# A fused add-and-reduce in block one's attention, and a narrower gate product in block two's mLSTM

## The chip, the cores and the metric

The kernel runs on one core of a Trainium2 chip. A core has a matrix engine (TensorE, PE in the profile, with PEld for its weight loads), a vector engine (VectorE, DVE), a scalar engine (ScalarE, ACT), GpSimd (POOL, all but unused here) and SyncE (SP), which here only issues DMAs. Each engine works through its own list of instructions in order, and they wait for one another through semaphores. The metric is the device time in microseconds (us) of one execution. All arithmetic is in float32.

## What is computed

The reference runs two transformer blocks on a sequence of 256 rows of width 1024. Cut to what the change touches, the first block's attention has heads of this form (the moba, selected, window and differential heads):

```python
s = einsum(q, k) * scale + bias[distance]     # bias includes the causal mask
m = max(s); e = exp(s - m); p = e / sum(e)
out = p @ v
```

and the second block begins with an mLSTM mixer over 512 rows (256 of context, 256 of sequence):

```python
x_m = h @ w_up                                # 1024 -> 2048
x_c = silu(dwconv(x_m))
v     = x_m @ w_v                             # 2048 -> 2048, four heads of 512
gates = x_c @ w_gates + b_gates               # 2 directions x (4 input + 4 forget gates)
li, lf = gates[:4], log_sigmoid(gates[4:])    # then running sums and maxima over time
```

## The kernel before

Dense products take float32 operands that are split into a high and a low part. ACT writes the high part (a rounding copy), DVE writes the low part (the difference), and PE adds three products (high*high, high*low, low*high). `weights_to` splits a ring slot of weights (lines 1408 and 1911), `feed_to(q)` splits the input chunks up to chunk q (lines 1432 and 1936); both engines have a function of each name, and PE's `linear` (lines 848 and 853) waits for `slot_done` and `x_done`. There is room for two weight slots and, for inputs 512 wide, for two input chunks. So the split of chunk q waits until PE has finished chunk q-2. The order of all this on each engine is the order in which the code is written.

In block one's attention the 28 head units run in pairs, p = 0 to 13, in each of two layers (`NP`, `UNITS`). Of the 56 units 40 take the long softmax: pairs 0, 1, 5, 6 and 8 to 13 of each layer. Pairs 2 and 3 are stick-breaking heads, pairs 4 and 7 compressed ones. For a pair PE writes the scores into a PSUM bank (`scores`, lines 1044 to 1048). DVE's `logits` scales them and adds the bias (line 2069, 384 columns: 128 for the first 128 query rows, 256 for the second) and takes two negated maxima (lines 2071 and 2072). ACT's `softmax_exp` takes two exponentials with their sums (lines 1516 and 1517, each followed by a read of the accumulator). DVE divides (lines 2131 to 2144). PE transposes (lines 1113 and 1117), ACT copies the transposes out of PSUM (lines 1554 and 1556), PE multiplies by the values (lines 1139 to 1148). In PE's order the scores of pair p come ahead of the transposes of pair p-2; in DVE's order the logits of pair p come ahead of the division of pair p-1. In pairs 2 to 10, and after the last ones, PE also does one unit of another product (`ada_unit`, line 978), whose 32-column stationary operand goes to four column groups of the array in turn. The bias tables are made once, in layer 0, by 24 reversed copies on DVE between the split inputs of a projection (lines 2018 and 2019).

Block two begins with four up-projections `m_up`, of which the convolution (ACT lines 1646 and 1665, DVE lines 2203 and 2205) and the silu (ACT line 1669) follow one group behind. Then come on PE the gate product (line 1201: 16 products of a 128x128 stationary block, of which only 16 columns are not zero, with 512 columns of x_c), all 16 chunks of the first value head `m_v` 0 (line 853, 12 products a chunk) and four transposes of gate rows (line 1211). DVE meanwhile adds the gate biases (lines 2236, 2237), and works out the gate rows with scans (lines 2251 to 2255), between which it splits the chunks of `m_v` 0.

Of the kernel before, what the change touches and what calls it, by code (L numbers as in the profile page):

```python
# [19 lines left out]
P = 128  # L20
F32 = mybir.dt.float32
ALU = mybir.AluOpType
# [8 lines left out]
DEPTH = 2  # L31
EPS = 1e-6
NEG = -1e30
HD = 64
CMP_N = 15
# [21 lines left out]
MH = 4  # L57
MK = 16
AH = 8
A_SCALE = 192 ** -0.5  # L60
# [226 lines left out]
def ticket_plan():  # L287
# [53 lines left out]
    for i in range(4):  # L341
        n.add(("m_up", i), 4)
    n.add("m_gates")
    n.add("m_aT")
    for h in range(MH):
# [83 lines left out]
def build(nc, tokens, stream, side, params, params1, consts, onehot, out, scratch):  # L429
    with ExitStack() as ctx:  # L430
# [383 lines left out]
        def _(pe):  # L814
# [377 lines left out]
            for i in range(1, 4):  # L1192
                linear(G("m_up", i))
            n = N("m_gates")
            pe.wait_ge(gates_full, 16)
            wd = gate_weights.rearrange("p (k n) -> p k n", k=MK)
            if n >= BANKS:
                pe.wait_ge(bank_free[n % BANKS], n // BANKS)
            for k in range(MK):
                pe.wait_ge(silu_ready, seen(silu_ready))  # L1200
                ins = mm(ps(n), wd[:, k, :], xc[:, k, :], start=(k == 0), stop=(k == MK - 1))  # L1201
            ins.then_inc(bank_full[n % BANKS], 1)

            linear(G("m_v", 0))

# [172 lines left out]
        def _(act_):  # L1378
# [97 lines left out]
            for l in range(DEPTH):  # L1476
# [35 lines left out]
                def softmax_exp(i):  # L1512

                    s = sbuf[:, i % 6, :]
                    act_.wait_ge(logits_ready, seen(logits_ready))
                    do(s[:, 0:128], s[:, 0:128], ACT.Exp, bias=st[:, i, 0:1], accum_out=st[:, i, 2:3])
                    do(s[:, 128:384], s[:, 128:384], ACT.Exp, bias=st[:, i, 1:2], accum_out=st[:, i, 3:4]).then_inc(exp_ready, 1)

# [129 lines left out]
            for i in range(5):  # L1648
                if i < 4:
                    nxt = G("m_up", i)  # L1650
                for k in range(KD):
                    if i < 4:
                        feed_to(nxt.q0 + k)
                    if i:
                        for p in range(4):
                            if k != (1 + p if i < 4 else 1 + p // 2):
                                continue
                            j = 4 * (i - 1) + p
                            n = N(("m_up", i - 1), p)
                            act_.wait_ge(bank_full[n % BANKS], n // BANKS + 1)  # L1660
                            if j >= 4:

                                act_.wait_ge(silu_ready, j - 3)
                            centre_tap(mqk[:, j % 4, :], n, T2, par_at("mconv_w", 3 * j, 3), par_at("mconv_b", j))
                            do(xm[:, j, :], ps(n), ACT.Copy).then_inc(bank_free[n % BANKS], 1)  # L1665
                    if i and 0 <= k - (3 if i < 4 else 2) < 4:
                        j = 4 * (i - 1) + k - (3 if i < 4 else 2)
# [8 lines left out]
            exp_ln_tables()  # L1676
            feed_to(G("m_v", 0).q0 + 1)
            act_.wait_ge(bank_free[N("m_gates") % BANKS], N("m_gates") // BANKS + 1)

# [5 lines left out]

            feed_to(G("m_v", 0).q0 + 9)

# [207 lines left out]
        def _(dve):  # L1895
# [99 lines left out]
            for l in range(DEPTH):  # L1995
# [16 lines left out]
                if l == 0:  # L2012
# [3 lines left out]
                    for b in range(12):  # L2016
                        feed_to(first + 2 + b // 2)
                        v.tensor_copy(bias[:, b, 0:128], hankel[:, b, 0:128][:, ::-1])
                        v.tensor_copy(bias[:, b, 128:384], hankel[:, b, ::-1])
                    for q in range(2):  # L2020
# [32 lines left out]
                def logits(p):  # L2053

                    for i in (2 * p, 2 * p + 1):
# [12 lines left out]
                        else:  # L2068
                            stt(s, ps(n, 0, 384), scale, bias[:, u["bias"], :], ALU.mult, ALU.add).then_inc(bank_free[n % BANKS], 1)  # L2069
                            dve.wait_ge(bank_free[n % BANKS], n // BANKS + 1)  # L2070
                            v.tensor_reduce(st[:, i, 0:1], s[:, 0:128], AX, ALU.max, negate=True)
                            v.tensor_reduce(st[:, i, 1:2], s[:, 128:384], AX, ALU.max, negate=True
                                            ).then_inc(logits_ready, 1)

# [142 lines left out]
            for i in range(5):  # L2217
                if i < 4:
                    nxt = G("m_up", i)
                for k in range(KD):  # L2220
                    if i < 4:
                        feed_to(nxt.q0 + k)
                    p = k - (2 if i < 4 else 1)
                    if i and 0 <= p < 4:
# [7 lines left out]

            feed_to(G("m_v", 0).q0 + 1)
            n = N("m_gates")
            dve.wait_ge(bank_full[n % BANKS], n // BANKS + 1)
# [411 lines left out]
def pack_stream(x):  # L2647
# [46 lines left out]
    for i in range(4):  # L2694
        group(("m_up", i), a[:, T2 * i:T2 * (i + 1)])
    gates = np.zeros((MK * P, P), np.float32)
    for z in range(2):
        for g in range(2):
            gates[:, 64 * g + 32 * z:64 * g + 32 * z + MH] = np.asarray(x["m_w_gates_2"])[0, z, :, g * MH:(g + 1) * MH]
    put(DEPTH * SIDE_W, gates, s=side)  # L2700
    wv, wqk, wog = (np.asarray(x[k][0]) for k in ("m_w_v_2", "m_w_qk_2", "m_w_og_2"))
# [42 lines left out]
```

## Time and profile before

| what | value |
|---|---|
| time, median of 3 runs | 2231.39 us (2231.14 to 2231.97) |
| the profiled execution | 2232.09 us, of which its span is 2230.3 us |
| mean granted TensorE clock | 0.996 of full speed |
| PE busy | 2157.2 us, 97% of the span |
| DVE busy | 1342.1 us, 60% |
| ACT busy | 1182.3 us, 53% |

The span runs from the first to the last instruction that the profiler recorded; 1.8 us of the profiled execution lie around it. "Busy" is the union of an engine's instructions. Since PE is busy for nearly all of the span, only two things can shorten it: less work on PE, or fewer and shorter gaps in it.

### The profile page before, as it was taken

Reading aid. Unit: us, or ns where it says so; the run is one execution under the profiler, and the core shown is the slowest. Engines: PE = TensorE matmul, PEld = TensorE weight load, DVE = VectorE, ACT = ScalarE, POOL = GpSimd, SP = SyncE. Lnnn points to the kernel's source line nnn. Section 1 sums busy time; section 2 is a strip of 40 time slices with the busy share of each in tenths; the row PEclk is TensorE's granted clock in tenths of the full one; section 3 lists DMA queues with packets and bytes.
Section 4 is the critical chain, followed back from the end, with each engine's and each line's share of the span. In section 5 each row is a group of like instructions: output and inputs, shape, how many; then the busy total and the mean of one; then the engine's idle time right before and its main releaser. Section 6 shows DMA issues by size and latency. Waiting matters only on the chain.

```text
span 2230.3 us, 33370 instructions
## 1 busy us (share of the span) xinstructions
PE 2157.2 (97%) x13416; PEld 1800.8 (81%) x13416; DVE 1342.1 (60%) x2219; ACT 1182.3 (53%) x2000; POOL 0.2 (0%) x4
## 2 busy tenths in 40 slices
PE   8989999989999999999999999999999998999998
PEld 8769999859999768887677677868888876679998
DVE  5776645785665665445665665366666346656764
ACT  4665545575554754444434343366655336547764
POOL 0000000000000000000000000000000000000000
PEclk9999999999999999999999999999999999999999
DMA  8735665754574222222122123414222322224542
GB/s 311 283 140 181 229 233 182 281 195 146 182 300 155 110 76 94 95 95 95 57 76 76 57 76 125 158 57 170 97 98 103 137 76 95 80 85 146 182 170 95
DMA packets 45719, 312.27 MB, mean 140 GB/s; under 512 B 4951, under 2 KB 7255, under 8 KB 8580
## 3 DMA queue, kind: packets, MB, share of 16 engines
q1 hardware_dynamic: 45572, 310.20, 38.8%
q8 instruction: 106, 1.74, 0.3%
q14 instruction: 41, 0.34, 0.0%
HBM read 309.11 MB, written 1.07 MB: 139 GB/s over the span
## 4 chain that ended last, share of the span: by engine, by line
PE 83%; DVE 9%; ACT 5%; issue 1%; DMA 0%; ACTq 0%; DVEq 0%; SPq 0%
PE bank L848 63%; PE bank L853 8%; DVE ws L1911 2%; ACT ws L1408 2%; PE bank L1268 2%; DVE xs L1936 1%; PE bank L1239 1%; DVE hT L2069 1%; PE bank L978 1%; PE bank L1356 1%; PE bank L1201 1%; PE bank L1335 1%; DVE arena L2345 1%; ACT xs L1432 1%; PE bank L871 1%
## 5 line engine op out<-in xcount | busy, mean ns | idle before, releaser
L848 PE MATMUL bank<-xs,ws 128*128 128x256 f32 (+1 forms) x9600 | 1553.6, 323 | 23.6 <-DVE xs L1936 14.3
L848 PEld LDWEIGHTS bank<-xs,ws 128*128 128x128 f32 x9600 | 1386.6, 190 | 191.5 <-DVE xs L1936 28.7
L1911 DVE TENSOR_TENSOR ws<-ring,ws 128x1024 fp32r<-128x1024 f32 x462 | 545.5, 1222 | 269.1 <-ACT ws L1408 268.9
L1408 ACT ACTIVATE ws<-ring 128x1024 fp32r<-128x1024 f32 x462 | 462.8, 1049 | 281.5 <-PE bank L848 271.7
L1936 DVE TENSOR_TENSOR xs<-arena,xs 128x512 fp32r<-128x512 f32 (+1 forms) x286 | 162.3, 582 | 297.4 <-ACT xs L1432 296.0
L1432 ACT ACTIVATE xs<-arena 128x512 fp32r<-128x512 f32 (+1 forms) x286 | 148.9, 538 | 325.7 <-PE bank L848 220.8
L853 PE MATMUL bank<-ws,xs 128*128 128x512 f32 (+1 forms) x1008 | 229.5, 387 | 4.0 <-DVE xs L1936 2.9
L1936 DVE TENSOR_TENSOR xs<-hT,xs 128x512 fp32r<-128x512 f32 (+1 forms) x216 | 133.5, 620 | 153.1 <-ACT xs L1432 152.9
L1432 ACT ACTIVATE xs<-hT 128x512 fp32r<-128x512 f32 (+1 forms) x216 | 122.9, 572 | 193.3 <-PE bank L848 184.4
L853 PEld LDWEIGHTS bank<-ws,xs 128*128 128x128 f32 x1008 | 187.2, 188 | 44.4 <-DVE xs L1936 5.1
L1933 DVE SCALAR_TENSOR_TENSOR xs<-xT,par,xs 128x256 fp32r<-128x256 f32 x112 | 51.2, 480 | 11.9 <-ACT xs L1430 11.9
L1430 ACT ACTIVATE xs<-xT,par 128x256 fp32r<-128x256 f32 x112 | 51.8, 495 | 7.3 <-DVE xT L1951 7.3
L978 PE MATMUL bank<-arena,cs 128*32 128x256 f32 x768 | 49.9, 391 | 0.0
L1442 ACT ACTIVATE arena<-xT 128x512 f32<-128x512 f32 (+1 forms) x52 | 28.5, 563 | 36.2 <-DVE xT L2398 26.6
L1646 ACT ACTIVATE arena<-bank,par 128x512 f32<-128x512 f32 (+1 forms) x60 | 41.5, 691 | 10.3 <-PE bank L848 10.3
L1268 PE MATMUL bank<-arena 128*128 128x512 f32 (+1 forms) x128 | 42.7, 488 | 0.1
L2203 DVE SCALAR_TENSOR_TENSOR arena<-arena,par 128x510 f32<-128x510 f32 (+1 forms) x60 | 38.8, 647 | 3.8 <-ACT arena L1665 3.8
L2205 DVE SCALAR_TENSOR_TENSOR arena<-arena,par 128x510 f32<-128x510 f32 (+1 forms) x60 | 39.2, 653 | 2.1
L1268 PEld LDWEIGHTS bank<-arena 128*128 128x128 f32 x128 | 24.1, 190 | 18.3 <-issue 15.3
L978 PEld LDWEIGHTS bank<-arena,cs 128*32 128x32 f32 x768 | 21.7, 110 | 18.3 <-issue 6.9
L1117 PE MATMUL bank<-con,hT 128*128 128x128 f32 x144 | 23.1, 291 | 7.2 <-DVE hT L2144 4.6
L2398 DVE SCALAR_TENSOR_TENSOR xT<-bank,mod,xT 128x256 f32<-128x256 f32 x48 | 20.4, 479 | 15.1 <-PE bank L873 15.1
(266 smaller groups left out, 1363.7 us busy)
## 6 DMA issues: line engine op xcount, KB each, us to landing
ring<-in_stream SPq DMA_DIRECT2D x232, 1024.0 KB, 4.8
arena<-in_side SPq DMA_DIRECT2D x57, 1024.0 KB, 6.9
arena<-bias_vectors SPq DMA_DIRECT2D x1, 1536.0 KB, 9.0
hT<-in_tokens SPq DMA_DIRECT2D x1, 1024.0 KB, 5.2
arena<-in_tokens SPq DMA_DIRECT2D x1, 1024.0 KB, 13.0
out<-arena SPq DMA_DIRECT2D x2, 512.0 KB, 3.5
arena<-in_params SPq DMA_DIRECT2D x1, 918.0 KB, 8.5
arena<-bias_vectors SPq DMA_DIRECT2D x1, 706.0 KB, 10.6
```

The source lines that it names most:

```text
L848: ins = mm(ps(n, c, c + g.T), a[wi][:, p * P:(p + 1) * P], x[xi], start=first, stop=last)
L853: ins = mm(ps(n, 0, width), x[xi][:, (p // nh) * P:(p // nh + 1) * P], a[wi][:, (p % nh) * 512:(p % nh) * 512 + width], start=first, stop= ...
L978: ins = mm(bank[n % BANKS][c:c + 32, 0:T], cs[:, k, 2 * ADA_B - 2 - 2 * u:2 * ADA_B + 30 - 2 * u], wd[:, k, :], start=(u == 0 and k < 4), ...
L1268: ins = mm(ps(n, T_AT[st_], T2), mv[:, st_, h * T2 + e * P:h * T2 + (e + 1) * P], mP[:, 0, OFF[st_]:OFF[st_] + T2 - T_AT[st_]], start=(st_ ...
L1408: do(ws[:, i % 2, 0, c], ring[:, w % R, c], ACT.Copy).then_inc(w_high, 2 // halves_in)
L1430: do(split_x(q, 0), source(g, k), ACT.Identity, scale=par_at(g.gain, k)).then_inc(x_high, 1)
L1432: do(split_x(q, 0), source(g, k), ACT.Copy).then_inc(x_high, 1)
L1646: return do(dst, ps(n, 0, cols), ACT.Identity, scale=w[:, 1:2], bias=b)
L1911: ins = v.tensor_tensor(ws[:, i % 2, 1, c], ring[:, w % R, c], ws[:, i % 2, 0, c].bitcast(F32), ALU.subtract)
L1933: stt(split_x(q, 1), source(g, k), par_at(g.gain, k), split_x(q, 0).bitcast(F32), ALU.mult, ALU.subtract).then_inc(x_done, 1)
L1936: v.tensor_tensor(split_x(q, 1), source(g, k), split_x(q, 0).bitcast(F32), ALU.subtract).then_inc(x_done, 1)
L2205: stt(d3[:, :, 0:T - 1], s3[:, :, 1:T], w[:, 2:3], d3[:, :, 0:T - 1], ALU.mult, ALU.add).then_inc(conv_ready, 1)
```

## The change

In block one: the scaled addition and the two maxima become two fused instructions (`tensor_tensor_reduce`), one for 128 and one for 256 columns. Each adds the bias to the scores, multiplies by minus the scale, writes the result and also gives its minimum. The bias table is therefore multiplied by 1/scale where it is made, the exponential takes the scale -1, and ACT waits for the release of the scores' bank in place of `logits_ready`.

In block two: the gate product has a 128x32 stationary operand, and its 16 products go to the four column groups in turn, so that four partial sums lie in the four row groups of the bank. ACT copies the bank to SBUF, and one more product (`m_grows`) with a 0/1 matrix adds the four parts and spreads the rows. PE does chunks 0 to 2 of `m_v` 0 ahead of the gate product, chunk 3 between it and `m_grows`, and the others behind. ACT and DVE split chunks 0 to 2 within the last round of the convolution (k = 0, 2, 4), chunks 3 and 4 and the second weight slot behind it, and the other chunks six places further on between the scans. The gate weights are packed differently on the host, in the same slot; their DMA stays the same.

```diff
+GATES_AT = 3
...
@@ PE
             for i in range(1, 4):
                 linear(G("m_up", i))
+            linear(G("m_v", 0), 0, GATES_AT)
             n = N("m_gates")
             pe.wait_ge(gates_full, 16)
-            wd = gate_weights.rearrange("p (k n) -> p k n", k=MK)
+            wd = gate_weights[:, 0:32 * MK].rearrange("p (k n) -> p k n", k=MK)
...
             for k in range(MK):
                 pe.wait_ge(silu_ready, seen(silu_ready))
-                ins = mm(ps(n), wd[:, k, :], xc[:, k, :], start=(k == 0), stop=(k == MK - 1))
+                c = 32 * (k % 4)
+                ins = mm(bank[n % BANKS][c:c + 32, :], wd[:, k, :], xc[:, k, :], start=(k < 4), stop=(k >= MK - 4))
             ins.then_inc(bank_full[n % BANKS], 1)
-            linear(G("m_v", 0))
+            linear(G("m_v", 0), GATES_AT, GATES_AT + 1)
+            pe.wait_ge(bank_free[n % BANKS], n // BANKS + 1)
+            n = N("m_grows")
+            pe.wait_ge(bank_free[n % BANKS], n // BANKS)
+            mm(ps(n), gate_weights[:, 32 * MK:32 * MK + P], grow[:, 5, :], start=True, stop=True).then_inc(bank_full[n % BANKS], 1)
+            linear(G("m_v", 0), GATES_AT + 1)
@@ ACT, block one
-                    act_.wait_ge(logits_ready, seen(logits_ready))
-                    do(s[:, 0:128], s[:, 0:128], ACT.Exp, bias=st[:, i, 0:1], accum_out=st[:, i, 2:3])
+                    act_.wait_ge(bank_free[n % BANKS], n // BANKS + 1)
+                    do(s[:, 0:128], s[:, 0:128], ACT.Exp, bias=st[:, i, 0:1], scale=-1.0, accum_out=st[:, i, 2:3])
...
@@ ACT, block two
+                    if i == 4 and k in (0, 2, 4):
+                        feed_to(G("m_v", 0).q0 + k // 2, False)
...
             exp_ln_tables()
-            feed_to(G("m_v", 0).q0 + 1)
-            act_.wait_ge(bank_free[N("m_gates") % BANKS], N("m_gates") // BANKS + 1)
+            feed_to(G("m_v", 0).q0 + 3)
+            weights_to(G("m_v", 0).s0 + 1)
+            feed_to(G("m_v", 0).q0 + 4)
+            n = N("m_gates")
+            act_.wait_ge(bank_full[n % BANKS], n // BANKS + 1)
+            do(grow[:, 5, :], ps(n), ACT.Copy).then_inc(bank_free[n % BANKS], 1)
+            feed_to(G("m_v", 0).q0 + 5)
+            act_.wait_ge(bank_free[N("m_grows") % BANKS], N("m_grows") // BANKS + 1)
@@ DVE, block one
-                        v.tensor_copy(bias[:, b, 128:384], hankel[:, b, ::-1])
+                        v.tensor_scalar(bias[:, b, 128:384], hankel[:, b, ::-1], unscale, None, ALU.mult)
...
-                            stt(s, ps(n, 0, 384), scale, bias[:, u["bias"], :], ALU.mult, ALU.add).then_inc(bank_free[n % BANKS], 1)
-                            dve.wait_ge(bank_free[n % BANKS], n // BANKS + 1)
-                            v.tensor_reduce(st[:, i, 0:1], s[:, 0:128], AX, ALU.max, negate=True)
-                            v.tensor_reduce(st[:, i, 1:2], s[:, 128:384], AX, ALU.max, negate=True
-                                            ).then_inc(logits_ready, 1)
+                            added = bias[:, u["bias"], :]
+                            v.tensor_tensor_reduce(s[:, 0:128], ps(n, 0, 128), added[:, 0:128], -scale, LARGE, ALU.add, ALU.min,
+                                                   st[:, i, 0:1])
+                            v.tensor_tensor_reduce(s[:, 128:384], ps(n, 128, 384), added[:, 128:384], -scale, LARGE, ALU.add, ALU.min,
+                                                   st[:, i, 1:2]).then_inc(bank_free[n % BANKS], 1)
@@ DVE, block two
+                    elif k in (0, 2, 4):
+                        feed_to(G("m_v", 0).q0 + k // 2, False)
...
-            feed_to(G("m_v", 0).q0 + 1)
-            n = N("m_gates")
+            feed_to(G("m_v", 0).q0 + 3)
+            weights_to(G("m_v", 0).s0 + 1)
+            feed_to(G("m_v", 0).q0 + 4)
+            n = N("m_grows")
             dve.wait_ge(bank_full[n % BANKS], n // BANKS + 1)
...
             v.tensor_scalar(grow[64:128, 2, :], grow[64:128, 0, :], 0.0, None, ALU.min).then_inc(dve_own, 1)
+            feed_to(G("m_v", 0).q0 + 6)
             dve.wait_ge(dve_own, own(dve_own))
-            feed_to(G("m_v", 0).q0)
             dve.wait_ge(lng_ready, seen(lng_ready))
...
-            q = G("m_v", 0).q0
+            q = G("m_v", 0).q0 + 6
```

## Rows read from the trace of the kernel before

**Rows 1.** The page's first lines: span, and PE's busy time.

```profile
span 2230.3 us, 33370 instructions
PE 2157.2 (97%) x13416; PEld 1800.8 (81%) x13416; DVE 1342.1 (60%) x2219; ACT 1182.3 (53%) x2000; POOL 0.2 (0%) x4
```

**Rows 2.** Timeline of DVE, layer 0, pair 10: start us, us, engine, line [idle before].

```profile
128.44 0.55 DVE L2069 SCALAR_TENSOR_TENSOR hT<-bank,arena 128x384 f32<-128x384 f32 x1
129.03 0.29 DVE L2071 TENSOR_REDUCE arena<-hT 128x1 f32<-128x128 f32 x1
129.23 0.41 DVE L2072 TENSOR_REDUCE arena<-hT 128x1 f32<-128x256 f32 x1
129.56 0.55 DVE L2069 SCALAR_TENSOR_TENSOR hT<-bank,arena 128x384 f32<-128x384 f32 x1
...
132.00 0.55 DVE L2069 SCALAR_TENSOR_TENSOR hT<-bank,arena 128x384 f32<-128x384 f32 x1
```

**Rows 3.** Groups by line and shape, 64 to 150: xcount | busy, mean ns | idle before, releaser.

```profile
L1516 ACT ACTIVATION_READ_ACCUMULATOR hT<-hT,arena 128x1 f32 x20 | 3.7, 187 | 0.0
...
L2111 DVE TENSOR_TENSOR_SCAN arena<-arena 128x256 f32<-128x256 f32 x4 | 2.7, 665 | 0.0
...
L2111 DVE TENSOR_TENSOR_SCAN arena<-arena 128x128 f32<-128x128 f32 x4 | 1.7, 417 | 0.0
```

**Rows 4.** Groups by line, 64 to 150 (layer 0): PE's transposes.

```profile
L1117 PE MATMUL bank<-con,hT 128*128 128x128 f32 x72 | 11.7, 293 | 3.2 <-DVE hT L2144 1.9 <-ACT hT L1582 1.3
...
L1113 PE MATMUL bank<-con,hT 128*16 128x128 f32 x8 | 1.3, 274 | 0.7 <-DVE hT L2144 0.7
```

**Rows 5.** Groups by line, 432 to 505 (layer 1): the same transposes.

```profile
L1117 PE MATMUL bank<-con,hT 128*128 128x128 f32 x72 | 11.5, 288 | 4.0 <-DVE hT L2144 2.7 <-ACT hT L1582 1.3
```

**Rows 6.** Timeline of PE: pair 12 of layer 0, pair 0 of layer 1.

```profile
142.00 1.01 PE L1117 MATMUL bank<-con,hT 128*128 128x128 f32 x6 [0.81 <-DVE hT L2144]
...
446.52 1.00 PE L1117 MATMUL bank<-con,hT 128*128 128x128 f32 x6 [0.83 <-DVE hT L2144]
```

**Rows 7.** Timeline of ACT, end of layer 0: pair 13's first exponential, pair 12's copies.

```profile
140.20 0.40 ACT L1516 ACTIVATE hT<-hT,arena 128x128 f32<-128x128 f32 x1
...
142.59 0.95 ACT L1556 ACTIVATE hT<-bank 128x384 f32<-128x384 f32 x2
```

**Rows 8.** Groups by line, 40 to 64, where the bias tables are made: PE.

```profile
L848 PE MATMUL bank<-xs,ws 128*128 128x256 f32 x198 | 23.9, 283 | 0.0
```

**Rows 9.** Chain that ended last, 804 to 871: start us, us, engine, line, records.

```profile
804.77 5.73 PE bank L848 x24
...
810.50 13.75 PE bank L1201 x32
...
831.44 5.75 PE bank L853 x24
...
842.75 27.49 PE bank L853 x120
870.24 0.41 PE bank L1211 x4
```

**Rows 10.** The same chain elsewhere: 32-column products on four column groups.

```profile
118.30 1.00 PE bank L978 x16
...
1456.15 1.11 PE bank L881 x8
```

**Rows 11.** Timeline of ACT and DVE behind the last up-projection.

```profile
812.60 0.63 ACT L1665 ACTIVATE arena<-bank 128x512 f32<-128x512 f32 x1
...
814.92 0.75 DVE L2205 SCALAR_TENSOR_TENSOR arena<-arena,par 128x510 f32<-128x510 f32 x1
...
816.35 1.28 ACT L1385 ACT_TABLE_LOAD   x1
```

**Rows 12.** Groups by line, 804 to 875: splitting an input chunk on DVE and ACT.

```profile
L1936 DVE TENSOR_TENSOR xs<-arena,xs 128x512 fp32r<-128x512 f32 x18 | 12.4, 692 | 21.3 <-ACT xs L1432 21.1
...
L1432 ACT ACTIVATE xs<-arena 128x512 fp32r<-128x512 f32 x18 | 11.2, 629 | 24.7 <-PE bank L853 24.7
```

More of the change, by code:

```diff
@@ L33 @@
 NEG = -1e30
+LARGE = 3e38
 HD = 64
@@ L343, in ticket_plan @@
     n.add("m_gates")
+    n.add("m_grows")
     n.add("m_aT")
@@ L1193, in _ @@
                 linear(G("m_up", i))
+            linear(G("m_v", 0), 0, GATES_AT)
             n = N("m_gates")
             pe.wait_ge(gates_full, 16)
-            wd = gate_weights.rearrange("p (k n) -> p k n", k=MK)
-            if n >= BANKS:
-                pe.wait_ge(bank_free[n % BANKS], n // BANKS)
+            wd = gate_weights[:, 0:32 * MK].rearrange("p (k n) -> p k n", k=MK)
+            pe.wait_ge(bank_free[n % BANKS], n // BANKS)
             for k in range(MK):
                 pe.wait_ge(silu_ready, seen(silu_ready))
-                ins = mm(ps(n), wd[:, k, :], xc[:, k, :], start=(k == 0), stop=(k == MK - 1))
+                c = 32 * (k % 4)
+                ins = mm(bank[n % BANKS][c:c + 32, :], wd[:, k, :], xc[:, k, :], start=(k < 4), stop=(k >= MK - 4))
             ins.then_inc(bank_full[n % BANKS], 1)
-            linear(G("m_v", 0))
+            linear(G("m_v", 0), GATES_AT, GATES_AT + 1)
+            pe.wait_ge(bank_free[n % BANKS], n // BANKS + 1)
+            n = N("m_grows")
+            pe.wait_ge(bank_free[n % BANKS], n // BANKS)
+            mm(ps(n), gate_weights[:, 32 * MK:32 * MK + P], grow[:, 5, :], start=True, stop=True).then_inc(bank_full[n % BANKS], 1)
+            linear(G("m_v", 0), GATES_AT + 1)
             pe.wait_ge(rows_ready, seen(rows_ready))
@@ L1512, in softmax_exp @@
                 def softmax_exp(i):
-                    s = sbuf[:, i % 6, :]
-                    act_.wait_ge(logits_ready, seen(logits_ready))
-                    do(s[:, 0:128], s[:, 0:128], ACT.Exp, bias=st[:, i, 0:1], accum_out=st[:, i, 2:3])
-                    do(s[:, 128:384], s[:, 128:384], ACT.Exp, bias=st[:, i, 1:2], accum_out=st[:, i, 3:4]).then_inc(exp_ready, 1)
+                    s, n = sbuf[:, i % 6, :], N(("S", l, i))
+                    act_.wait_ge(bank_free[n % BANKS], n // BANKS + 1)
+                    do(s[:, 0:128], s[:, 0:128], ACT.Exp, bias=st[:, i, 0:1], scale=-1.0, accum_out=st[:, i, 2:3])
+                    do(s[:, 128:384], s[:, 128:384], ACT.Exp, bias=st[:, i, 1:2], scale=-1.0, accum_out=st[:, i, 3:4]).then_inc(exp_ready, 1)
                 for i in range(2):
@@ L1684, in _ @@
             do(grow[64:128, 1, :], grow[64:128, 1, :], ACT.Ln, bias=one[64:128, :]).then_inc(lng_ready, 1)
-            feed_to(G("m_v", 0).q0 + 9)
+            feed_to(G("m_v", 0).q0 + 12)
             act_.wait_ge(rows_ready, seen(rows_ready))
@@ L2017, in _ @@
                         feed_to(first + 2 + b // 2)
-                        v.tensor_copy(bias[:, b, 0:128], hankel[:, b, 0:128][:, ::-1])
-                        v.tensor_copy(bias[:, b, 128:384], hankel[:, b, ::-1])
+                        unscale = math.sqrt(HD if b < 8 else HD // 2)
+                        v.tensor_scalar(bias[:, b, 0:128], hankel[:, b, 0:128][:, ::-1], unscale, None, ALU.mult)
+                        v.tensor_scalar(bias[:, b, 128:384], hankel[:, b, ::-1], unscale, None, ALU.mult)
                     for q in range(2):
@@ L2695, in pack_stream @@
         group(("m_up", i), a[:, T2 * i:T2 * (i + 1)])
-    gates = np.zeros((MK * P, P), np.float32)
+    gates, spread = np.zeros((MK * P, 32), np.float32), np.zeros((32, P), np.float32)
     for z in range(2):
         for g in range(2):
-            gates[:, 64 * g + 32 * z:64 * g + 32 * z + MH] = np.asarray(x["m_w_gates_2"])[0, z, :, g * MH:(g + 1) * MH]
-    put(DEPTH * SIDE_W, gates, s=side)
+            at = MH * (2 * g + z)
+            gates[:, at:at + MH] = np.asarray(x["m_w_gates_2"])[0, z, :, g * MH:(g + 1) * MH]
+            spread[at:at + MH, 64 * g + 32 * z:64 * g + 32 * z + MH] = np.eye(MH)
+    gates = gates.reshape(MK, P, 32).transpose(1, 0, 2).reshape(P, 32 * MK)
+    side[DEPTH * SIDE_W, :, 0:32 * MK + P] = np.concatenate([gates, np.tile(spread, (4, 1))], 1)
     wv, wqk, wog = (np.asarray(x[k][0]) for k in ("m_w_v_2", "m_w_qk_2", "m_w_og_2"))
```

## The prediction

> **What bounds the kernel now.** I read the page first: PE is busy for 97% of the span [rows 1], so nothing counts but work that leaves PE and gaps that close in it. Both places of the change are then read by who ends PE's gaps. In the attention that is DVE: with no wait of its own it goes from one pair's logits to the next pair's in 3.56 us (128.44 to 132.00), and the two units' logits take 2 x 1.12 us of that [rows 2]. PE's transposes idle until the division on DVE is done: 1.9 + 0.7 us in layer 0 [rows 4], 2.7 us in layer 1 [rows 5], to which I add the same 0.7 us of its compressed pairs, since these run alike. That is 6.0 us of gaps with DVE's name on them. The other 1.3 us in each layer end on ACT, in the stick-breaking pairs, which the change doesn't touch. In block two the chain of waits is PE itself: 13.75 us of gate product, then sixteen chunks [rows 9].
>
> **The fused logits.** Removed for each of the 40 units: one addition, which with the wait behind it holds DVE for 0.59 us (128.44 to 129.03), and two reductions of 0.20 and 0.33 us (to 129.23, to 129.56), 1.12 us in all [rows 2]. Added: two instructions of 128 and 256 columns that read, write and carry a running minimum. No row shows one, so I bound it. Below stand the two reductions alone, 0.53 us, for they carry a running value over the same columns [rows 2]. Above stands the scan, the one row that carries a value and also writes each element: 0.42 + 0.67 = 1.08 us [rows 3]. I take 0.75 us, nearer to the reductions, because the running value is all that the scan pays double for and a reduction carries it at full rate; the other 0.2 us are for the read from PSUM and the two results. Nothing excludes a price above the scan's; that is rival three. So 0.37 us less per unit and 0.74 per pair.
>
> How much arrives? Pair 0 gains nothing in either layer: its exponentials wait in front of ACT's copies of the projection, and pair 1's scores wait for those. In layer 0 pair 1's division isn't late for PE either. From pair 4 on, PE waits for the division in front of its transposes. Those waits are 0.2 to 0.6 us each, under the 0.74 us that a pair saves, so up to pair 9 they all go, and PE's own order is late next. At the end of the layer it is ACT: pair 13's first exponential starts at 140.20, its second has to wait for DVE, and only behind both come the copies at 142.59 [rows 7], the output projection's input and its weights. PE could gain all of its 2.6 us; I reckon that ACT reaches these copies 2.1 us earlier, because once the second exponential doesn't wait, its own two exponentials and two copies in a pair are the order that counts. So 2.1 us in layer 0, the wait of 0.81 us at 142.00 included [rows 6]. Layer 1 has the same pairs, 2.1 us, and at its start a wait of 0.83 us [rows 6] that layer 0 lacks, as there PE turns the context in between. Of that 0.75 us go. Sum 2.1 + 2.1 + 0.75 = 4.95 us; ends: 6.0 us, all gaps, and 0.3 us, if the unit costs the scan's 1.08.
>
> The exponential now waits for the bank's release, which is signalled by the second fused instruction, as `logits_ready` was by the second reduction: nothing more is queued. The scores' bank is freed later than by the single addition, but PE comes round to it eight banks on. The 24 bias copies become 24 multiplications on DVE while PE runs without any gap (0.0 us idle [rows 8]); they cost nothing, and if they took twice as long DVE would still be ahead.
>
> [...]
>
> **The narrow gates.** Removed: 13.75 us (810.50 to 824.25) [rows 9]. Added: sixteen products of 512 columns on four column groups. The same kind exists: four of them took 1.11 us, and eight of 256 columns took 1.00 us [rows 10], so that sixteen take at most 4 x 1.11 = 4.4 us and, by columns, 4 x 1.00 = 4.0 us. I take 4.0. The spreading product is one full product, 13.75 / 16 = 0.86 us. PE's work falls by 13.75 - 4.0 - 0.86 = 8.9 us.
>
> Against it stand the gaps. Before: from 804.77 to 870.24 are 65.47 us; the work in it is 5.73 + 13.75 + 16 chunks of 27.49 / 10 = 2.75 us, 63.5 us [rows 9]. So 2.0 us of gaps. After: chunk 0 can be split from 807.6 on, where PE ends the chunk two before (half of 5.73 behind 804.77), and runs at 810.5. Chunk 1 stands on ACT behind the copies of the last up-projection, which end at 813.2 [rows 11]; with 0.63 and 0.69 us of splitting [rows 12] it is ready at 814.5, 1.2 us after chunk 0 ends (813.3). DVE holds there with the taps of three convolutions queued behind it. Each is two passes of 0.75 us that overlap a little [rows 11], 1.45 us, so that chunk 2, behind two of them and with 0.7 us of splitting, is ready at 818.0, when PE has been idle for 0.8 us. PE ends it at 820.8. The last silu, behind the third convolution and 0.63 us long like ACT's other passes over 512 columns [rows 12], ends at 820.2: the gates start at 820.8 and end at 824.8. ACT meanwhile loads its table (1.28 us [rows 11]) and splits chunk 3 and the second weight slot, so chunk 3 and the spreading product run without a gap, to 828.4, and chunk 4 to 831.2. DVE needs three passes of at most 0.75 us behind 828.4 for the biases and then 0.69 us for chunk 5, which is just in time; ACT's three steps of the logarithm stand in front of chunk 6, which I find 0.3 us late. The scans have chunks six places further on, one per 2.75 us, and fit as before. Gaps 1.2 + 0.8 + 0.3 = 2.3 us, 0.3 more than before. The four transposes at 870.24 come 8.6 us earlier.
>
> SP's order holds no new wait: the slots of `m_v` 0 are called for by splits that shift by some 3 us, each used ten later. From the second value head on all is as before.
>
> **Sum.** 4.95 + 8.6 = 13.55 us. Against the profiled execution, whose span of 2230.3 us [rows 1] has 1.8 us around it: 2232.1 - 13.55 = 2218.55. The median of the runs, 2231.39, lies 0.7 us lower: 2217.9.
>
> **Rivals.** [...]
>
> Two: the gate product doesn't do what it says, its four column groups run one behind the other. Then 16 x 0.86 stay, 0.86 and 0.3 us come on top, and only the attention gains: 2231.4 + 1.2 - 4.95 = 2227.6. Against it speak both rows of the same kind [rows 10]. [...]
>
> Three, slower: the fused instruction costs more than what it replaces. 16 units in each layer (pairs 5, 6, 8 to 13) lie where DVE sets the pace, so an excess of e gives 32e; from e = 8.6 / 32 = 0.27, a unit of 1.39 us, it takes back all that the gates give. Two instructions at the scan's price, each followed by a read of its accumulator like ACT's 187 ns, would be 1.08 + 0.37 = 1.45 us [rows 3]: 32 x 0.33 = 10.6 us lost, 2231.4 - 8.6 + 10.6 = 2233.4. Against it speaks that a reduction puts its result out within its 0.20 us.
>
> **How the numbers follow.** The forecast, 2217.9, gets 0.66; rival one 0.20 (2222.8); rival two 0.07 (2227.6); rival three 0.07 (2233.4). The forecast's own ends: 6.0 us of attention and 9.2 of gates (no gap more than before, 3.7 us of gates) give 2216.2; 3 us and 7 give 2221.4. The range reaches from 2215.5 to 2224.5, so that rival one lies in it and two and three are left out. A change below 0.2%, 4.5 us, can't be told from none. Faster by more, below 2226.9: the forecast, rival one and a little of rival two, 0.87; within: the rest of two and half of three, 0.09; slower by more, above 2235.9: the other half of three, 0.04.
>
> **What would show it.** Right: in pairs 8 and 9 DVE goes from logits to the next logits in about 1.5 us per pair, PE's waits on the division of 0.2 to 0.8 us are gone but for remnants, and PE's own order or ACT ends them; 4 us of gates; a gap of about 1 us in front of chunk 1 and one in front of chunk 2; the four transposes 8.6 us closer to the last up-projection. Wrong: fused instructions of 0.5 us and more each, gates over 5 us, gaps over 3 us up to chunk 6, a granted clock that falls in the gate product, or any stage outside these two that changes its length by more than 0.5 us.

## The result, and the profile after

The changed kernel takes 2214.54 us (median of 4 runs, 2213.27 to 2218.87) where the kernel before took 2231.57 us beside it: 17.0 us less, a ratio of 0.9927 (95% interval 0.991 to 0.9944). The forecast was 2217.9 us with a range from 2215.5 us, so the sign is right and the gain is larger than the range allowed. The page of the changed kernel, against [rows 1]:

```profile
span 2217.0 us, 33416 instructions
PE 2146.9 (97%) x13418; PEld 1797.4 (81%) x13418; DVE 1321.5 (60%) x2259; ACT 1178.4 (53%) x2001; POOL 0.2 (0%) x4
```

PE's busy time falls by 10.3 us and DVE's by 20.6 us; PE is still busy for 97% of the span. The profiled execution of the changed kernel is the longest of its four (2218.87 us): its first input arrived 2.0 us later than in the execution of before (PE's first products at 8.44 us, before at 6.54; the first of a projection at 17.36 and 15.35), and from 2122 to 2125 us the granted clock stood at 0.50, which cost 1.5 us. Neither lies near the change. So I compare lengths of stages, not points of time. The chain of waits gives them: in each layer, the start of a projection of 240 products and the first row behind the last wait of the attention (start us, us, engine, line, records). First the kernel before, then the changed one:

```profile
34.79 28.92 PE bank L848 x240
149.83 5.30 PE bank L848 x42
387.63 28.92 PE bank L848 x240
500.49 5.29 PE bank L848 x42
```

```profile
36.80 28.91 PE bank L851 x240
148.60 5.29 PE bank L851 x42
386.38 28.91 PE bank L851 x240
493.78 5.29 PE bank L851 x42
```

Layer 0 goes from 149.83 - 34.79 = 115.04 us to 111.80 us, 3.24 us less; layer 1 from 112.86 to 107.40 us, 5.46 us less. Together 8.7 us, where I had forecast 4.95.

The gates, against [rows 9], in the chain of the changed kernel:

```profile
798.07 3.71 PE bank L851 x15
...
811.34 3.01 PE bank L856 x12
814.35 3.57 PE bank L1205 x32
817.92 2.94 PE bank L856 x12
820.86 0.86 PE bank L1211 x2
...
824.51 30.46 PE bank L856 x132
854.98 0.40 PE bank L1220 x4
```

From 798.07 to the four transposes at 854.98 are 56.91 us; before, 65.47 us. That is 8.56 us less, and the forecast was 8.6. The sixteen narrow products take 3.57 us (L1205), the spreading product 0.86 us (L1211). The stretch that the chain leaves PE in, between 801.78 and 811.34, holds the two waits in front of chunks 1 and 2 (timeline of PE; in brackets the idle time ahead and what ended it):

```profile
807.85 3.04 PE L856 MATMUL bank<-ws,xs 128*128 128x512 f32 x12 [1.32 <-DVE xs L1953]
811.34 3.01 PE L856 MATMUL bank<-ws,xs 128*128 128x512 f32 x12 [0.46 <-DVE xs L1953]
```

All other stages have the length that they had, to 0.5 us, but for the fall of the clock at 2122 us.

The fused unit, against [rows 2], in the timeline of DVE of the changed kernel, the same pair:

```profile
128.20 0.29 DVE L2088 CUSTOM_DVE_ANT_0 hT<-bank,arena 128x128 f32<-128x128 f32 x1 [0.43 <-PE bank L1051]
128.42 0.08 DVE L2088 DVE_READ_ACCUMULATOR2_ANT arena<- 128x1 f32 x1
128.42 0.42 DVE L2090 CUSTOM_DVE_ANT_0 hT<-bank,arena 128x256 f32<-128x256 f32 x1
128.76 0.08 DVE L2090 DVE_READ_ACCUMULATOR2_ANT arena<- 128x1 f32 x1
128.76 0.29 DVE L2088 CUSTOM_DVE_ANT_0 hT<-bank,arena 128x128 f32<-128x128 f32 x1
...
131.67 0.29 DVE L2088 CUSTOM_DVE_ANT_0 hT<-bank,arena 128x128 f32<-128x128 f32 x1 [0.93 <-PE bank L1051]
```

A unit goes from 128.20 to 128.76: 0.56 us, where I took 0.75 and the three old instructions took 1.12. Each fused instruction is followed by a read of its accumulator (0.08 us), which starts together with the next instruction. From start to start the fused instructions take 0.22 and 0.34 us here, where the old reductions alone took 0.20 and 0.33 [rows 2], so that the read adds at most 0.02 us. In this pair DVE now waits for PE's scores (0.43 and 0.93 us) instead of PE for DVE.

That left three readings of the 3.75 us that I had not forecast: the price of the unit, what of it arrives, or something beside it, such as the clock. The experiments separate them.

### The profile page after: what moved, and what is told of

It is laid out like the page before. It is cut to its first block, busy times and chain, and to the rows that moved or that the text cites. A ratio compares the mean times of both kernels' runs of the same rounds, so it can differ in the third digit from the quotient of the medians.

```text
span 2217.0 us, 33416 instructions
## 1 busy us (share of the span) xinstructions
PE 2146.9 (97%) x13418; PEld 1797.4 (81%) x13418; DVE 1321.5 (60%) x2259; ACT 1178.4 (53%) x2001; POOL 0.2 (0%) x4
## 4 chain that ended last, share of the span: by engine, by line
PE 85%; DVE 7%; ACT 6%; issue 1%; DMA 0%; ACTq 0%; DVEq 0%; SPq 0%
PE bank L851 64%; PE bank L856 8%; DVE ws L1928 2%; ACT ws L1417 2%; PE bank L1277 2%; PE bank L981 1%; DVE xs L1953 1%; PE bank L1248 1%; PE bank L1365 1%; PE bank L1344 1%; DVE arena L2367 1%; ACT xs L1441 1%; PE bank L1120 1%; PE bank L874 1%; PE bank L1259 0%
## 5 line engine op out<-in xcount | busy, mean ns | idle before, releaser
L1631 ACT ACTIVATE arena<-arena 128x512 f32<-128x512 f32 x32 | 19.5, 630 | 18.1 <-DVE arena L2197 18.1
```

## The experiments

The table gathers what they gave; the times are medians, with (1) for a single execution. "Layer" is the length of the attention as read above, "gates" runs from the last wait of the up-projection to the four transposes, by the timeline of PE. Layer 0 has a fall of the clock in most traces, worth about 1.5 us, and it is to be read with that in mind: in the rows "before again" and "unit of 0.89" it is missing, in the row of the attention alone and the first of the gates alone it came earlier than elsewhere, at 101 us and partly beside a wait for ACT, which makes layer 0 some 1 us shorter, and the unit of 1.22 us has a second one, at 143.7 us.

| kernel | us per unit | time, us | layer 0 | layer 1 | gates |
|---|---|---|---|---|---|
| before | 1.12 | 2231.57 | 115.04 | 112.86 | 65.40 |
| before again | 1.12 | 2231.09 (1) | 113.54 | 112.91 | |
| gates alone | 1.12 | 2221.96 | 113.96 | 112.84 | 56.87 |
| gates alone, again | 1.12 | 2224.56 (1) | 115.08 | 112.90 | |
| attention alone | 0.56 | 2221.92 | 111.00 | 107.40 | 65.45 |
| changed | 0.56 | 2214.54 | 111.80 | 107.40 | 56.84 |
| unit of 0.76 | 0.76 | 2214.48 | 111.78 | 107.79 | 56.91 |
| unit of 0.89 | 0.89 | 2216.54 | 110.59 | 108.37 | 56.86 |
| unit of 1.09 | 1.09 | 2221.13 | 114.45 | 110.67 | 56.86 |
| unit of 1.09, again | 1.09 | 2223.16 (1) | 114.49 | 110.71 | |
| unit of 1.22 | 1.22 | 2226.25 (1) | 117.08 | 113.04 | |

### The two parts, each alone

The first kernel is the one before with the hunks of block one's attention alone, the second the changed kernel with these hunks taken back:

```diff
-                            stt(s, ps(n, 0, 384), scale, bias[:, u["bias"], :], ALU.mult, ALU.add).then_inc(bank_free[n % BANKS], 1)
-                            dve.wait_ge(bank_free[n % BANKS], n // BANKS + 1)
-                            v.tensor_reduce(st[:, i, 0:1], s[:, 0:128], AX, ALU.max, negate=True)
...
+                            v.tensor_tensor_reduce(s[:, 0:128], ps(n, 0, 128), added[:, 0:128], -scale, LARGE, ALU.add, ALU.min,
+                                                   st[:, i, 0:1])
...
```

> The kernel before with the fused logits only (bias table, fused instructions, exponentials); gate product and value chunks as before. Theory P (the fused unit is cheaper than I took it, 0.56 us against 0.75, and the attention term is simply larger): both layers together 7 to 8.7 us shorter than before, so about 2223 to 2224.5 us, and a trace in which the point behind the attention of layer 0 moves by -3.2 us and that of layer 1 by some -4 us more, with no difference anywhere else. Theory K (the term of 4.95 us was right and the rest was a granted clock that happened to stay up in layer 1 of the one profiled execution): 4.95 us shorter, 2226.6 us. Theory X (the two parts help each other): the gains of this kernel and of the gates alone do not add up to 17.0 us.

> The changed kernel with the logits, the bias table and the exponentials of before; narrow gates and the order of the value chunks stay. By my sum 8.6 us shorter than before, 2223.0 us, with the stage of the gates at 56.9 us as in the changed kernel (65.5 before). If theory X held, it would be 10 us or more, or 7 or less. The attention should show again every wait that ended behind DVE, and the trace says whether the clock in layer 1 falls at about 456 us again with the old logits, as one theory (the clock falls because of how PE runs there) has it, or not, as the other (it differs from execution to execution) has it.

Attention alone: 2221.92 us against 2230.58, ratio 0.9959 (0.9946 to 0.9973), 8.7 us less. Gates alone: 2221.96 us, ratio 0.9961 (0.9947 to 0.9974), 8.6 us less. The sum, 17.3 us, is the gain of the change, 17.0, within what the runs can tell: the parts don't help each other. The medians alone would not carry this, since in the traces of both kernels a fall of the clock near 1872 us is half as long as the one at 1880 us in the kernel before, which is worth 1.1 us; the stages leave that out and add up too: the gates are 8.5 us shorter with the old logits as well (65.40 to 56.87), and layer 1 is 5.5 us shorter with the old gates as well (112.86 to 107.40). The gates came out as forecast; the term of the attention alone is wrong, as theory P has it (whether by the price of the unit, as P says, comes next), and not by a clock that happened to stay up in one execution only: layer 1 takes 107.40 us in both traces with fused logits, and 112.84 us with the old ones.

### The price of the unit

Reductions whose results nobody reads stand ahead of the fused instructions, so that a unit costs DVE 0.76, 0.89, 1.09 or 1.22 us:

```diff
+                            v.tensor_reduce(st[:, i, 6:7], bias[:, u["bias"], 0:128], AX, ALU.max)
                             added = bias[:, u["bias"], :]
```

This is the kernel with 0.76 us; the one with 0.89 reduces 256 columns, the one with 1.09 has one reduction of 256 and one of 128, the one with 1.22 two of 256.

> The changed kernel with one more reduction of 128 columns on DVE ahead of the two fused instructions of each of the 40 units; nobody reads its result. By the row of before it holds DVE for 0.20 us, so that a unit costs 0.76 us, what I had forecast. Theory P1 (the gain follows the price of the unit): the attention gives back what a unit of 0.75 us was forecast to miss, 3.5 us, so the kernel stands at about 2218 us. Theory P2 (the price was not what counted; below some 0.9 us per unit PE's round trip through ACT's copies is late next, and my reckoning of what arrives was too low): within 1 us of the changed kernel, 2214.5 to 2215.5 us. In P2 the trace shows the pairs 8 to 10 at the same 3.5 us per pair as in the changed kernel.

> The changed kernel with one more reduction of 256 columns per unit: 0.56 + 0.33 = 0.89 us. A pair with two such units costs DVE 0.66 us more than in the changed kernel. DVE there stands idle for some 0.9 us per pair before the logits in pairs 11 to 13 and for less in the earlier ones; if this slack is the measure, 0.89 us lies at its edge, and the kernel loses 1 to 3 us against the changed one, 2215.5 to 2217.5 us. If the gain went with the price, in proportion, it would lose (0.89 - 0.56) / (1.12 - 0.56) x 8.7 = 5.1 us, 2219.6 us.

> The changed kernel with two more reductions, of 256 and 128 columns, ahead of the fused instructions of each unit; nobody reads them. A unit then costs 0.56 + 0.33 + 0.20 = 1.09 us, nearly the 1.12 us of the three old instructions, and the fused form stays. If it is the price of the unit alone that counts, the waits that end behind DVE are all back, the attention gains next to nothing and the kernel stands 8 us above the changed one, at 2222.5 us; if the old form cost something of its own (the wait in the middle of it), the kernel stays some us lower. On the clock in layer 1: theory D (PE's gaps that end behind DVE bring it down) expects it to fall at 455 to 460 us as with the old logits, 1.5 us; theory R (it differs from execution to execution) expects it to be as likely up as down.

The timeline of DVE in the kernel with 0.76 us shows that the unit costs what it should, 126.09 to 126.85:

```profile
126.09 0.28 DVE L2087 TENSOR_REDUCE arena<-arena 128x1 f32<-128x128 f32 x1
...
126.85 0.28 DVE L2087 TENSOR_REDUCE arena<-arena 128x1 f32<-128x128 f32 x1
```

With this unit, the one that I had forecast, the kernel takes 2214.48 us (ratio 0.9925, 0.9912 to 0.9939): nothing is lost against the changed one, and in the traces layer 0 is as long as in the changed kernel and layer 1 0.39 us longer. P2 holds, P1 falls: my price was too high, but that isn't where the 3.75 us come from. At 0.89 us the kernel takes 2216.54 us (2214.75 to 2218.34) and layer 1 is 0.97 us longer than in the changed kernel. DVE's slack is used up there: PE's transposes wait for it again, in pair 0 and in pair 12 of layer 1 (timeline of PE):

```profile
442.04 1.00 PE L1120 MATMUL bank<-con,hT 128*128 128x128 f32 x6 [0.38 <-DVE hT L2163]
...
484.13 1.00 PE L1120 MATMUL bank<-con,hT 128*128 128x128 f32 x6 [0.21 <-DVE hT L2163]
```

At 1.09 us most is given back: 2221.13 us (ratio 0.9955, 0.9938 to 0.9972), 6.6 us above the changed kernel. I had expected 8; the missing 1.4 us are about what the clock in layer 1 is worth (below). From 1.09 to 1.22 us per unit layer 1 grows by 2.37 us for 0.13 us, as if 18 units of the layer stood on the path, where rival three had put 16. Layer 0 grows by 2.63 us, but there the longer unit has its second fall of the clock.

### The column groups

All sixteen narrow products go to one column group, in one chain of sums:

```diff
-                c = 32 * (k % 4)
-                ins = mm(bank[n % BANKS][c:c + 32, :], wd[:, k, :], xc[:, k, :], start=(k < 4), stop=(k >= MK - 4))
+                ins = mm(bank[n % BANKS][0:32, :], wd[:, k, :], xc[:, k, :], start=(k == 0), stop=(k == MK - 1))
```

> The changed kernel with all sixteen narrow products on the first column group, one chain of sums in 32 rows, and a spreading product over 32 rows; the result is the same sum. If the four column groups run beside one another (the forecast), the gate product goes back from 3.6 us to about 16 x 0.86 = 13.75 us or, since the products are only 32 columns wide, not below 16 x 0.22 x 4; the kernel then loses some 10 us against the changed kernel, 2224.7 us. If it is the narrowness and not the column groups that makes the product cheap, it stays at 3.6 us and the time at 2214.5 us.

The chain of this kernel:

```profile
812.72 13.85 PE bank L1204 x32
```

3.57 us become 13.85 us, as much as the full-width products of before (13.75 [rows 9]): narrowness by itself saves nothing, and four column groups in turn run 3.9 times as fast as one. The stage is 67.40 us long, 10.6 us more than in the changed kernel; the time is 2226.48 us (2223.64 to 2227.51), 12 us more. The other 1.4 us lie outside the stage; the profiled execution has a fall of the clock at 2130 us, worth 1.5 us, and of the ten runs the five with the lowest mean clock (0.995) are the five slowest. Rival two is excluded.

### What the order of the value chunks is worth

> The changed kernel with ACT's split of chunk 1 of the first value head moved ahead of the second pair of centre taps and copies of the last up-projection (k = 1 in place of 2). My step said: chunk 1 is late because its split stands on ACT behind those copies. If so, the wait in front of chunk 1 (1.32 us in the changed kernel) goes; chunk 2 ends some 1.6 us earlier, unless the last silu, which moves with DVE's taps, then ends later than chunk 2: 56.9 us of the stage become 55.2 to 55.5 us, the kernel 2212.9 us. If it is DVE's queue that is late, the stage stays at 56.9 us or the wait only moves to chunk 2.

```diff
-                    if i == 4 and k in (0, 2, 4):
-                        feed_to(G("m_v", 0).q0 + k // 2, False)
+                    if i == 4 and k in (0, 1, 4):
+                        feed_to(G("m_v", 0).q0 + (k + 1) // 2, False)
```

This is ACT's copy of the lines; DVE's is as it was. In the timeline of PE both waits are gone:

```profile
801.83 8.76 PE L856 MATMUL bank<-ws,xs 128*128 128x512 f32 x36
810.52 3.64 PE L1205 MATMUL bank<-arena 128*32 128x512 f32 x32
```

Chunks 0 to 2 run as 36 products without a gap, then the gates. The stage takes 54.96 us, 1.88 us less than in the changed kernel (1.32 + 0.46 us of waits, and a little). The time is 2211.50 us (2210.48 to 2212.80), ratio 0.991 (0.9894 to 0.9927): the fastest kernel of the study, 3.0 us below the changed one, of which the stage explains 1.9; the two fastest of its four runs had a mean clock of 0.998. So the step on chunk 1 was right, down to its cause: ACT's queue. The same edit cures chunk 2, because DVE had been holding the split of chunk 1 in front of its taps (in the changed kernel it idles there for 2.45 us, to 807.10, until ACT's split is done).

> The changed kernel with the gate product behind the second value chunk in place of the third. My step said that the third chunk covers the wait for the last silu. If so, PE waits for the last silu, which ends at 813.4 us in the changed kernel, from the end of chunk 1 (810.9) on, 2.5 us, and the chunk behind the gates comes 2.0 us later than in the changed kernel: 2216.5 us. If the silu were not what the gates wait for, nothing changes but the order: 2214.5 us.

```diff
-GATES_AT = 3
+GATES_AT = 2
```

This one went another way. The time is 2214.87 us (ratio 0.9928, 0.9911 to 0.9944), no different from the changed kernel; the stage is 58.05 us long, 1.21 us more, where I had expected 2.0. In the timeline of PE the gate product starts straight behind chunk 1:

```profile
807.19 3.70 PE L1205 MATMUL bank<-arena 128*32 128x512 f32 x32
...
815.05 1.12 PE L1211 MATMUL bank<-arena 128*128 128x512 f32 x2 [1.21 <-ACT arena L1693]
```

It starts at 807.19 and ends at 810.83, while ACT's last silu runs from 809.17 to 809.80. The product takes the sixteen inputs one by one, so it need not wait for the last silu before it starts, which I had assumed. What the third chunk ahead of the gates covers is a later step: the spreading product waits 1.21 us for ACT's copy of the gates, which stands behind a table load, two chunks and a weight slot. (A later chunk waits 0.64 us as well, while the 0.46 us in front of chunk 2 are gone.)

### The clock in layer 1

Three more executions, and a unit longer than the old one:

> The kernel before, unchanged, for one more profiled execution. Theory O (the old logits bring the granted clock down in layer 1): it is below 0.8 again in the five us after 455, and the attention of layer 1 lasts 112.8 us again. Theory R (it differs from execution to execution): the clock is up in this one or in the gates alone once more, and layer 1 lasts 111.3 us, as the kernel with the unit of 1.09 us bears out (110.67 us with waits 0.6 us shorter and the clock up).

> The kernel with the gates alone once more, for a third execution of the old logits under the changed gates. Theory O: the granted clock falls at about 455 us again and layer 1 lasts 112.8 us. Theory R: up in this one or in the kernel before once more, 111.3 us.

> The fused unit stretched to 1.09 us once more. Theory O: the clock stays up in layer 1, which lasts 110.7 us again, as in all executions with the fused form. Theory R: the clock falls in some of them, then layer 1 lasts about 112.2 us.

> The changed kernel with two more reductions of 256 columns per unit: 0.56 + 2 x 0.33 = 1.22 us, longer than the 1.12 us of the old logits. A pair costs DVE 0.2 us more than with the old logits, so PE's waits for the division are longer than in the kernel before. Theory W (the length of PE's waits brings the clock down in layer 1): it falls at about 455 us, and layer 1 lasts 114 us. Theory F (something else about the old form does it): the clock stays up and layer 1 lasts about 112.3 us, 111.3 of the old form without the fall and 0.1 to 0.2 us at each of seven waits.

These are rows of PE by stretch (stretch, its length, PE's busy time and records, granted clock, DMA share, GB/s), of the kernel before, of the same kernel again, and of the unit of 1.09 us:

```profile
455.00:460.00 5.00, 4.44 (x36) 0.70 0.58 202
```

```profile
455.00:460.00 5.00, 5.00 (x39) 0.66 0.46 138
```

```profile
455.00:460.00 5.00, 4.80 (x52) 1.00 0.72 247
```

With the old logits the granted clock falls between 455 and 459 us in all four executions (0.70, 0.66, 0.66, and 0.84 followed by 0.82 where it straddles two rows), to 0.50 for 3.4 us, and layer 1 lasts 112.84 to 112.91 us. With the fused ones it stays at 1.00 in all ten, and so at the unit of 1.09 us, where PE's waits are nearly those of before. Theory O holds and R falls. The value of it: a unit of 1.09 us gives 110.67 and one of 1.22 us 113.04, so that 1.12 us with the clock up would give about 111.2; the old logits take 112.86, some 1.6 us more. The same difference stands directly in the traces, from pair 2's transposes to pair 3's (timeline of PE, the kernel before, then the changed one):

```profile
455.56 0.96 PE L1117 MATMUL bank<-con,hT 128*128 128x128 f32 x6 [1.34 <-ACT hT L1582]
...
460.69 0.87 PE L1117 MATMUL bank<-con,hT 128*128 128x128 f32 x6
```

```profile
453.29 0.96 PE L1120 MATMUL bank<-con,hT 128*128 128x128 f32 x6 [1.34 <-ACT hT L1591]
...
456.84 0.55 PE L1120 MATMUL bank<-con,hT 128*128 128x128 f32 x3
```

The kernel before takes 460.69 - 455.56 = 5.13 us, the changed one 456.84 - 453.29 = 3.55 us, 1.58 us less with the same work.

Why it falls stays open. In all four executions it falls within 2 us behind PE's wait of 1.34 or 1.35 us for ACT, but the changed kernel has the same wait and no fall. The unit of 1.22 us was made for the question: its first wait in layer 1 is 1.02 us long, longer than the 0.83 us of before [rows 6], and the clock stays at 1.00 (layer 1: 113.04 us, 0.7 us more than theory F had it). So at this place the length of PE's waits for DVE alone isn't what brings it down; in layer 0, though, this longest unit has a fall at 143.7 us that no other trace has. In layer 0 a fall comes with either form: eleven of the fourteen traces have it between 100 and 115 us, three have none (before again, the unit of 0.89, the gates at 2), and for the kernel before that is 115.04 against 113.54 us, 1.5 us for a fall.

## Why the prediction was right on the gates and short on the attention

**The narrow gates: right, by the forecast steps.** 3.57 us for 4.0, 0.86 for 0.86, gaps of 1.32 and 0.46 us for 1.2 and 0.8, and none for the 0.3 us in front of chunk 6; 8.56 us for 8.6. The sum is closer than its parts, and that is luck: gates and gaps as measured would have given 9.5 us, but the sixteen chunks took about 1 us longer than the 2.75 us each that I had put (chunk 1, behind its wait, 3.04 us). The column groups run beside one another (3.57 us on four, 13.85 us on one), as the rows of the same kind said [rows 10]. The change from narrow products to full ones shows no gap: the next chunk follows the gates at 817.92. That chunk takes 2.94 us, but the two chunks behind the full-width gate product of before were slow too (6.04 us where two others take 5.75), so no run here shows a price for that change. One supporting step was wrong without harm: the gates don't wait for the last silu before they start.

**The unit's price: mis-sized, but not what counted.** 0.56 us for 0.75, at the lower bound of 0.53. An added operand, an output and a read from PSUM cost next to nothing over the reduction alone: 0.21 and 0.345 us for 128 and 256 columns where the reductions took 0.20 and 0.33 [rows 2]. That the running value is what the scan pays double for was my estimate: 128 further columns cost the scan 0.25 us and a reduction 0.13 us [rows 2, 3], and the fused instruction, which carries the value and writes each element as the scan does, 0.135 us. So the scan [rows 3] was the wrong neighbour, and both chances on a dear unit fall, rival one (2222.8 us, the gates alone, with a unit of some 1.1 us) and rival three: three instructions and a wait between them became two, in half the time. But at 0.76 us the kernel is as fast.

**The step that failed: "How much arrives?"** It put the attention at 4.95 us and its upper end at 6.0 us, "all gaps": it took PE's idle time for all that a wait costs. Measured are 3.24 us in layer 0, and in layer 1 5.46 us, of which 1.58 are the clock: 7.1 us without it. Rows of PE over the length of each layer (columns as in the rows of the clock above), the kernel before, then the changed one:

```profile
34.79:149.83 115.04, 105.59 (x987) 0.99 0.65 243
387.63:500.49 112.86, 103.73 (x971) 0.98 0.66 241
```

```profile
36.80:148.60 111.80, 104.37 (x988) 0.98 0.68 250
386.38:493.78 107.40, 100.95 (x972) 1.00 0.69 253
```

PE's idle time (length less busy time) falls by 2.0 us in layer 0 and 2.7 us in layer 1: 4.7 us, near the 4.95 that I had reckoned. But its busy time falls too, with the same work: by 1.2 us in layer 0 and by 2.8 us in layer 1, of which 1.6 are the clock. So what the step put at nothing is 1.2 us in each layer that the profile calls busy, and the clock.

First, a part of each wait is hidden in the busy time. The same six transposes, three of each unit of a pair, take 1.00 us in one place and 0.88 in another, and not only behind a wait that the row shows (timeline of PE, kernel before):

```profile
135.03 1.00 PE L1117 MATMUL bank<-con,hT 128*128 128x128 f32 x6
...
138.65 1.01 PE L1117 MATMUL bank<-con,hT 128*128 128x128 f32 x6 [0.22 <-DVE hT L2144]
...
144.74 0.88 PE L1117 MATMUL bank<-con,hT 128*128 128x128 f32 x6
```

The weight loads of the last two rows show why (timeline of PEld): at 138.65 they come in two halves.

```profile
138.65 0.31 PEld L1117 LDWEIGHTS bank<-con,hT 128*128 128x128 f32 x3 [0.62 <-DVE hT L2144]
139.11 0.31 PEld L1117 LDWEIGHTS bank<-con,hT 128*128 128x128 f32 x3
...
144.74 0.64 PEld L1117 LDWEIGHTS bank<-con,hT 128*128 128x128 f32 x6 [0.17 <-issue]
```

PE waits a second time, for the division of the pair's second unit, which ends at 139.06 (timeline of DVE):

```profile
138.71 0.35 DVE L2144 TENSOR_SCALAR hT<-hT,arena 128x256 f32<-128x256 f32 x1
```

The record of the third transpose still runs then, so the row counts as busy throughout. At 135.03 this second wait stands alone: the first unit's division is just in time, the second's is not. Each such wait costs a group of six about 0.13 us. A wait also loses the overlap of the records of neighbouring products, about 0.07 us, which the idle column doesn't count (kernel before: the scores' row from 471.00 to 471.60, the transposes from 471.53). Together the waits of 0.57, 0.35, 0.27 and 0.81 us in layer 1 move the next transposes by 0.70, 0.41, 0.41 and 0.95 us.

Layer 0 by groups of lines in the changed kernel, against [rows 4]:

```profile
L1120 PE MATMUL bank<-con,hT 128*128 128x128 f32 x72 | 10.6, 283 | 1.3 <-ACT hT L1591 1.3
...
L1149 PE MATMUL bank<-hT,arena 128*64 128x256 f32 x48 | 8.3, 423 | 3.5 <-ACT hT L1565 3.4
...
L1116 PE MATMUL bank<-con,hT 128*16 128x128 f32 x8 | 1.2, 274 | 0.0
```

The transposes' own busy time falls from 11.7 to 10.6 us; 0.3 us of that is one group of before that ran while the clock was down (1.29 us at 104.93).

Second, the gaps themselves. All that bore DVE's name are gone: 1.9 + 0.7 us here, and in layer 1 too, where L1120 keeps 1.5 us, all on ACT. In their place PE waits longer for ACT: in front of the values 3.5 us where it was 2.9 in layer 0 and 3.0 in layer 1. So ACT did take something back, about as much as I had set aside, but not as I had it: its copies at the end of layer 0 were to come 2.1 us earlier, and they come at 141.43, 1.16 us earlier than before [rows 7] in an execution that started 2.0 us later, 3.2 us. That the idle time came out near the forecast is in part luck. (The step also says that pair 0 gains nothing in either layer, and then counts 0.75 us for layer 1's first wait, which is pair 0's; all of its 0.83 us went.)

**The clock.** "A granted clock" stood in the text only as something that might fall in the gate product. That a fall was already in the kernel before, in the stage that the change makes shorter, could be read in its clock by stretches, and the sum put it at nothing: 1.6 us.

**The sum.** 13.55 forecast, + 2.2 us of attention (7.1 for 4.95), + 1.6 us of clock, gates as they were: 17.3 us, beside 17.0 timed.

## What to carry to other kernels

Where waits of a busy engine are closed, don't take the sum of its idle columns for the ceiling: where records overlap, a short second wait counts as busy time, here 1.2 us in each layer beside 2.0 and 2.7 us of idle time. It shows where the same group of products takes longer in one place than in another, and in the starts of its weight loads. Once an engine is off the path its price doesn't matter: here the same stage was as fast, to 0.4 us, with a unit of 0.56 as of 0.76 us, gave back 1 to 2 us at 0.89 and most at 1.09; so ask first how far down a price has to go, and only then what it is. And read the granted clock of the stage that is changed before summing: a fall that is there can go with the change, and here it did.

## What the runs showed of the hardware that was not expected

- The fused add-and-minimum reads PSUM and SBUF, writes the full tile and costs as much as the reduction alone: 0.21 and 0.345 us for 128 and 256 columns; its accumulator read of 0.08 us starts together with the next instruction, while ACT's read after an exponential takes 0.187 us [rows 3].
- Sixteen products of 32 stationary columns take 3.57 us on four column groups in turn and 13.85 us on one.
- A wait within a series of short products need not show as idle time: six transposes with a wait between the third and the fourth are one row, busy for 1.01 us in place of 0.88.
- A fall of the granted clock in the attention costs 1.5 to 1.6 us. One place of layer 1 has it in four of four executions with the old logits and in none of ten with the fused ones, although a longer unit with longer waits of PE doesn't bring it back; why stays open.
